# RWKV vector work set beside the low-rank products, and cross-attention head norms beside the queries' product, in a hybrid decoder step

## The diff under test

In the low-rank stage the decay product of a tile and the `a` product of the same tile alternate, span by span, so that neighbours contract opposite halves of the partitions. DVE scales and squares the keys at this stage's start, and scans and corrects the decays as their sigmoids come. The vectors stage begins with the head sums of those squares; ACT loads one table that has both Ln and Exp at its start. DVE subtracts the decays right after the bonus product.

`head_norms` is gone as a stage. Key squares go to ACT behind each key tile of the memory product, pairs of squares are added by POOL, and PE's sums of keys, the transposes of values and the sums of two query heads stand behind units 0, 1, 2, 4 and 6 of the queries' product. The other two heads' sums follow it. ACT and DVE take query squares, inverse roots and scalings tile by tile, POOL adds the two squares of a head. SP loads the keys of samples 4 and 5 after the memory product, between the weights of the queries' product, and four more after its last unit; the store of normed keys moves ahead into this stage. The order of the samples' keys becomes 4, 5, 0, 1, 2, 3, 6, 7 everywhere.

```diff
+KEY_ORDER = (4, 5, 0, 1, 2, 3, 6, 7)
...
     def out_memory_query(self, i):
...
             def _(sp):
                 sp.dma_start(rows, self.d["mem"]).then_inc(self.inputs_loaded[0].sem, 16)
+                self.feed(sp, xq.at + SLOTS)
+                self.tile_done(sp, legs[1], 15)
+                sp.wait_ge(self.scale_ready.sem, norm.scale + 1)
+                for b0 in KEY_ORDER[0:2]:
+                    self.load_keys(sp, i, b0)
                 self.feed(sp, xo.at + SLOTS)
+                self.tile_done(sp, legs[2], KT - 1)
+                for b0 in KEY_ORDER[2:6]:
+                    self.load_keys(sp, i, b0)
+                self.store(sp, self.d[f"p_mv{i}"], kv[:, KT:])
+                sp.wait_ge(self.keys_scaled.sem, self.keys_scaled.at(1))
+                self.store(sp, self.d[f"p_mk{i}"], kv[:, 0:KT])
...
             def _(pe):
+                def key_sums():
+                    pe.wait_ge(self.keys_added.sem, self.keys_added.at(4))
+                    for h in range(4):
+                        ins = nc.tensor.matmul(self.ps[:, 4 + h // 2, (h % 2) * MEM:(h % 2 + 1) * MEM], self.const("ones"),
+                                               sqk[:, 2 * h], start=True, stop=True)
+                    ins.then_inc(self.keys_summed.sem, 1)
+
+                def value_tiles(m):
+                    if m == 0:
+                        pe.wait_ge(self.scale_ready.sem, norm.scale + 1)
+                        for o in (14, 15):
+                            self.tile_read(pe, legs[1], o)
+                    else:
+                        pe.wait_ge(self.keys_scale.sem, self.keys_scale.at(1))
+                    for j in range(KT):
+                        ins = nc.tensor.transpose(self.ps[:, 6 - 2 * m + j // 4, (j % 4) * P:(j % 4 + 1) * P],
+                                                  kv[:, KT + j, m * P:(m + 1) * P], self.const("ident"))
+                    ins.then_inc(self.values_turned.sem, 1)
+
+                def head_sums(h):
+                    pe.wait_ge(self.head_added.sem, self.head_added.at(h + 1))
+                    if h < 2:
+                        pe.wait_ge(self.values_kept.sem, self.values_kept.at(h + 1))
+                    else:
+                        pe.wait_ge(self.head_scale.sem, self.head_scale.at(h - 1))
...
-                self.product(pe, legs[2], self.x_ready(pe, norm))
+                self.product(pe, legs[2], self.x_ready(pe, norm), {
+                    0: key_sums, 1: lambda: value_tiles(0), 2: lambda: value_tiles(1), 4: lambda: head_sums(0),
+                    6: lambda: head_sums(1)})
+                head_sums(2)
+                head_sums(3)
...
             def _(act):
+                def query_square(o):
+                    self.tile_read(act, legs[2], o)
+                    if o >= 4:
+                        act.wait_ge(self.head_summed.sem, self.head_summed.at(o // 2 - 1))
+                    nc.scalar.activation(sqq[:, o % 4], q[:, o], ACT.Square).then_inc(self.head_squared.sem, 1)
...
+                query_square(0)
+                query_square(1)
+                value_kept(0)
+                value_kept(1)
+                query_square(2)
+                query_square(3)
+                query_square(4)
+                head_scale(0)
+                query_square(5)
+                query_square(6)
+                head_scale(1)
+                query_square(7)
+                head_scale(2)
+                head_scale(3)
...
             def _(dve):
...
                     self.scaled_tile(dve, legs[2], norm, o, self.tile_pair(q, o))
+                    if o == 2:
+                        key_tiles()
+                    if o == 6:
+                        head_tiles(0)
+                for h in range(1, 4):
+                    head_tiles(h)
...
     def rwkv_low_rank(self):
...
             def _(dve):
                 for j in range(4):
-                    dve.wait_ge(self.scalar_out.sem, self.scalar_out.at(2 + j))
-                    nc.vector.tensor_scalar(c[:, self.C_W + j], c[:, self.C_W + j], -float(np.exp(-0.5)), None, ALU.mult)
+                    ins = nc.vector.tensor_scalar(kk[:, j], k[:, j], self.param("k_k")[:, j:j + 1], None, ALU.mult)
+                self.dve.step(ins)
+                self.dve.step(nc.vector.tensor_tensor(sq, kk, kk, ALU.mult))
+                scan = self.cst[:, SCAN64_AT:SCAN64_AT + T]
+                for j in range(4):
+                    dve.wait_ge(self.scalar_out.sem, self.scalar_out.at(2 + 2 * j))
+                    self.dve.step(nc.vector.tensor_scalar(lw[:, j], lw[:, j], -float(np.exp(-0.5)), None, ALU.mult))
+                    self.dve.step(nc.vector.tensor_tensor_scan(cw[:, j], scan, lw[:, j, 0:T], 0.0, ALU.mult, ALU.add))
...
             def _(pe):
                 pe.wait_ge(self.scalar_out.sem, self.scalar_out.at(1))
-                for n in range(12):
-                    if n >= 4:
-                        pe.wait_ge(self.scalar_out.sem, self.scalar_out.at(n - 2))
...
+                for j in range(4):
+                    if j >= 2:
+                        pe.wait_ge(self.scalar_out.sem, self.scalar_out.at(2 * j - 1))
                     for s, (lo, hi) in enumerate(self.SPANS):
...
+                        for x, rows in enumerate((slice(0, 64), slice(64, P))):
+                            ins = nc.tensor.matmul(self.ps[:, 2 * ((2 * j + x) % 4) + s, 0:HALF], wa2[rows, j * P:(j + 1) * P],
+                                                   c[rows, RWA, lo:hi], start=True, stop=True)
...
     def rwkv_vectors(self):
...
             def _(act):
+                self.ln_exp()
+                act.wait_ge(self.tensor_out.sem, self.tensor_out.at(1))
+                self.act.step(nc.scalar.activation(self.eight(bon), banks, ACT.Ln, bias=self.eps))
+                self.act.tell(nc.scalar.activation(bon, bon, ACT.Exp, scale=-0.5), self.scalar_out)
                 act.wait_ge(self.vector_out.sem, self.vector_out.at(1))
-                self.act.tell(nc.scalar.activation(wa, kk, ACT.Square), self.scalar_out)
...
             def _(pe):
-                self.head_sums(pe, wa, self.scalar_out, 1)
-                pe.wait_ge(self.scalar_out.sem, self.scalar_out.at(2))
-                self.head_sums(pe, wc, self.vector_out, 2)
+                self.head_sums(pe, bon)
+                pe.wait_ge(self.scalar_out.sem, self.scalar_out.at(1))
+                pe.wait_ge(self.vector_out.sem, self.vector_out.at(1))
+                self.head_sums(pe, wc)
...
-        self.head_norms(0)
```

More of the change, by code:

```diff
@@ L616, in _, with value_kept, head_scale @@
                 self.product(pe, legs[1], mem_ready, {1: lambda: self.norm_sums(pe, norm)})
-                self.product(pe, legs[2], self.x_ready(pe, norm))
+                self.product(pe, legs[2], self.x_ready(pe, norm), {
[3 more added lines that the diff above has]
+                head_sums(3)
             @block.scalar
             def _(act):
+                def query_square(o):
[3 more added lines that the diff above has]
+                    nc.scalar.activation(sqq[:, o % 4], q[:, o], ACT.Square).then_inc(self.head_squared.sem, 1)
+                def value_kept(m):
+                    act.wait_ge(self.values_turned.sem, self.values_turned.at(m + 1))
+                    nc.scalar.activation(vm[:, m], self.banks(6 - 2 * m, 2), ACT.Copy).then_inc(self.values_kept.sem, 1)
+                def head_scale(h):
+                    act.wait_ge(self.head_summed.sem, self.head_summed.at(h + 1))
+                    if h >= 2:
+                        act.wait_ge(self.head_scaled.sem, self.head_scaled.at(h - 1))
+                    out = r[:, h % 2]
+                    self.act.step(nc.scalar.activation(out.rearrange("p (s n) -> p s n", s=2), self.pair(head_bank[h]), ACT.Ln,
+                                                       bias=self.eps, scale=1.0 / 256))
+                    nc.scalar.activation(out, out, ACT.Exp, scale=-0.5).then_inc(self.head_scale.sem, 1)
                 self.ln_exp()
@@ L639, in _ @@
                         self.product_read[o % 2].sem, 1)
+                    if o < KT:
+                        self.tile_read(act, legs[1], o)
+                        nc.scalar.activation(sqk[:, o], kv[:, o], ACT.Square).then_inc(self.keys_squared.sem, 1)
                     if o == 1:
                         self.norm_scale(act, norm)
+                act.wait_ge(self.keys_summed.sem, self.keys_summed.at(1))
+                flat = rk.rearrange("p h m -> p (h m)")
+                self.act.step(nc.scalar.activation(flat, self.banks(4, 2), ACT.Ln, bias=self.eps, scale=1.0 / 256))
+                nc.scalar.activation(flat, flat, ACT.Exp, scale=-0.5).then_inc(self.keys_scale.sem, 1)
+                query_square(0)
[12 more added lines that the diff above has]
+                head_scale(3)
             @block.gpsimd
@@ L1210, in rwkv_low_rank @@
         wa2, g2 = self.param("wa2"), self.param("g2")
```

(20 more changed lines are left out.)

193 lines of the change are left out of this document (82 added, 111 removed).

## What the kernel has to compute

```
w_log = -jax.nn.softplus(-(p['rwkv_w0'] + jnp.tanh(rw) @ p['rwkv_w2'])) - 0.5
decay = jnp.exp(-jnp.exp(w_log))
a = jax.nn.sigmoid(p['rwkv_a0'] + ra @ p['rwkv_a2'])
g = jax.nn.sigmoid(rg) @ p['rwkv_g2']
kk = l2norm((rk * p['rwkv_k_k']).reshape(hs)).astype(f32)
k2 = rk * (1.0 + (a - 1.0) * p['rwkv_k_a'])
```

```
k = rmsnorm(kv[..., :D_MODEL].reshape(b, l, X_HEADS, X_HEAD), xk_norm)
q = rmsnorm((h @ w_xq).reshape(b, t, X_HEADS, X_HEAD), xq_norm)
```

## The kernel as it stood

| | |
|---|---|
| median of 3 runs | 2300.88 us (2298.97 to 2304.31) |
| the profiled execution's own time | 2306.49 us |
| its span, first to last instruction | 2304.7 us |
| mean granted TensorE clock | 0.924 |

### One profiled run, no edit

One profiled execution on the slowest core, in us unless ns is written; L12 is line 12 of the kernel. 1 busy time (PEld: TensorE's weight loads), 2 busy tenths in 40 slices (PEclk: granted clock), 3 DMA queues, 4 the chain that ended last, 5 costly groups with the idle time before them and its releaser, 6 DMA issues. The chain is left out here.

```text
span 2304.7 us, 40520 instructions
## 1 busy us (share of the span) xinstructions
PE 2063.6 (90%) x17929; PEld 1925.3 (84%) x17929; DVE 1221.7 (53%) x1499; ACT 488.4 (21%) x783; POOL 186.9 (8%) x177
## 2 busy tenths in 40 slices
PE   7998558869988999999999979766599899999999
PEld 7998438759975999999999955466599669999999
DVE  5874364348533655554467445254584346555532
ACT  2221524132032211110011034431420322111000
POOL 2111012003000100000110000011120001000000
PEclk9998667789999999999999989777899999999999
DMA  4222000013463222232222240200233722222321
GB/s 178 83 83 68 18 19 4 1 37 104 147 232 152 92 91 91 90 99 98 78 86 91 91 150 1 83 2 5 92 129 128 298 80 90 91 91 91 115 88 62
DMA packets 52400, 209.11 MB, mean 91 GB/s; under 512 B 6450, under 2 KB 7090, under 8 KB 46258
## 3 DMA queue, kind: packets, MB, share of 16 engines
q1 hardware_dynamic: 52274, 207.30, 25.9%
HBM read 193.88 MB, written 13.40 MB: 90 GB/s over the span
## 5 line engine op out<-in xcount | busy, mean ns | idle before, releaser
L401 PE MATMUL ps<-mx_hi,w_hi 128*128 128x260 f32 x2560 | 520.5, 285 | 15.8 <-DVE w_lo L378 9.5
L401 PE MATMUL ps<-mx_hi,w_lo 128*128 128x260 f32 x2560 | 517.7, 284 | 0.0
L401 PE MATMUL ps<-mx_lo,w_hi 128*128 128x260 f32 x2560 | 517.4, 284 | 0.0
L401 PEld LDWEIGHTS ps<-mx_hi,w_hi 128*128 128x128 f32 x2560 | 396.8, 189 | 19.9 <-DVE w_lo L378 9.7
L401 PEld LDWEIGHTS ps<-mx_hi,w_lo 128*128 128x128 f32 x2560 | 396.9, 189 | 0.0
L401 PEld LDWEIGHTS ps<-mx_lo,w_hi 128*128 128x128 f32 x2560 | 396.2, 189 | 0.0
L376 DVE CAST w_hi<-w 128x1024 fp32r<-128x1024 f32 (+1 forms) x256 | 188.8, 737 | 307.1 <-PE ps L401 300.0
L378 DVE TENSOR_TENSOR w_lo<-w,w_hi 128x1024 fp32r<-128x1024 f32 (+1 forms) x256 | 329.5, 1287 | 8.8
L401 PE MATMUL ps<-hid_hi,w_hi 128*128 128x260 f32 x704 | 141.8, 283 | 0.0
L401 PE MATMUL ps<-hid_hi,w_lo 128*128 128x260 f32 x704 | 141.7, 283 | 0.0
L401 PE MATMUL ps<-hid_lo,w_hi 128*128 128x260 f32 x704 | 141.3, 282 | 0.0
(11 more groups left out here) (477 smaller groups left out, 2864.4 us busy)
## 6 DMA issues: line engine op xcount, KB each, us to landing
w<-in_w_gu SPq DMA_DIRECT2D x88, 512.0 KB, 3.2
w<-in_w_in SPq DMA_DIRECT2D x56, 512.0 KB, 3.3
w<-in_w_down SPq DMA_DIRECT2D x32, 704.0 KB, 4.0
w<-in_w_xkv SPq DMA_DIRECT2D x32, 512.0 KB, 3.2
scr<-in_mem_k SPq DMA_DIRECT2D x10, 1024.0 KB, 9.7
scr<-in_mem_v SPq DMA_DIRECT2D x10, 1024.0 KB, 11.2
w<-in_w_out SPq DMA_DIRECT2D x16, 512.0 KB, 3.3
w<-in_w_xq SPq DMA_DIRECT2D x16, 512.0 KB, 3.3
```

What stands on the lines that cost most here:

```text
L401: ins = nc.tensor.matmul(self.ps[:, 2 * (o % 2) + s, 0:b - a], w[:, k, :], v[:, x, a:b], start=first, stop=last)
```

## Timing with the edit

New time over old: 0.9842, so faster.

The changed kernel takes 2264.02 us (median of 4 runs, 2259.12 to 2268.38), the kernel before 2299.93 beside it (2296.79 to 2304.31): a ratio of 0.9842, 95% interval 0.9815 to 0.9869. Run again on another chip it took 2267.39 (2264.82 to 2270.18) beside 2298.10: 0.986, 0.9845 to 0.9876. So the kernel is faster by 31 to 36 us, and 2266 was forecast. Three of the forecast's steps came out otherwise than it said, with opposite signs.

The account below looks back on a forecast made before the run. PE, busy 90% of the span, was taken as the bound, each barrier-separated stage costing whatever ends last. Gains 4.7 + 15.9 + 6.8 + 7.9 = 35.3 gave 2271 from 2306.5 and 2265.6 from the median 2300.88: 2266, range 2259 to 2276.

Parts of the forecast that it names:

- Low-rank stage: Stage before the vectors stage: alternating row halves shorten it by 4.7 us, DVE's copies ending at 266.0 instead of 270.74.
- the two halves run side by side: Low-rank stage: eight 64-row products overlap when opposite halves are queue neighbours, 6.9 us in place of 12.6.
- Vectors stage: RWKV vectors stage: falls from 42.7 to 26.8 us, gain 15.9, or 12.3 at the other bound.
- so I take 1.0: first sums to S+3.8: Vectors stage, S its start: PE at full clock, so the first head sums take 3.6 us.
- DVE does not wait: Vectors stage: second head sums done by at most S+15, so DVE never waits for them.
- The forecast's other bound: Vectors stage all at clock 0.5: head sums 7.2 us each, DVE waits 3.6, gain 12.3.
- Queries' product and norms: Query product and head norms: 20.7 us removed, 5.5 inserted, 7.4 tail, 1.0 clock; gain 6.8 in layer 0, 7.9 in layer 1.
- the rival of the other side: Query product: inserted PE items wait and hold up the queue, 29 us a layer if all five do, 2324; chance 0.04.
- clock allowance: Tail behind the last scaled query tile: 1.0 us a layer added for small sums at half clock, 2.7 as bound.
- I count nothing: Attention: eighth key lands near 683, PE wants it at 684, so no cost; late stores cost at most 2.5 a layer.
- the rival's mechanism: Attention, late eighth key: PE waits because the stores land later, total 2268 to 2271; chance 0.09.
- the forecast's own signs of being wrong: Wrong if DVE idles over 1 us in the vectors stage, or PE idles inside the query product or at the eighth key.

Follow-up runs that it names:

- with the stores ahead: Changed kernel, with stores of memory values and keys issued inside the queries' product, ahead of the four last key loads: 2264.85 us (0.9853).
- a shorter tail alone: Changed kernel, with the last query head's two squares added on PE by accumulation, not on POOL: 2268.65 us (0.9861).
- the two edits together: Changed kernel, with stores ahead of the four key loads and PE adding the last head's squares: 2258.63 us (0.9815), again 2257.99 (0.9824).

## Afterwards

### Why the forecast held, step by step

**Low-rank stage: right, in size and in order.** The copies were to end near 266.0 on the time axis of before, in which the stage's first instruction began at 246.86: 19.1 after it. They end 19.2 after it (246.50 to 265.70). The step "the two halves run side by side" is shown by the same 32 records in 12.67 and 6.35 us. That PE's full-height products came faster than forecast (3.77 for 6.9, at the full clock) changed nothing, as the forecast had said, since DVE ends the stage.

**Vectors stage: the mechanism right, its clock wrong.** DVE's own line is 27.3 without a wait, 26.8 and half a microsecond of barrier forecast. The step that failed is "so I take 1.0: first sums to S+3.8", with "DVE does not wait". The clock rose earlier than before, as argued, but fell again at 265.3, while PE stood from 260.5 to 266.2 and DVE copied; that the standing is the cause, no run shows. The first sums took 6.68, and DVE waited 2.2. The forecast's other bound, 3.6 of waiting at 7.2 us each, follows the law found above (14.4 - 10.9 = 3.5). Seven profiles of kernels with these same two stages gave 27.3 three times and 28.9 to 29.5 four times, so the term should have been a range from 13.7 to 15.9, with its lower end the likelier.

**Queries' product and norms: right in kind, too small.** Insertions 5.16 for the 5.5 forecast, with none waiting, and so the rival of the other side didn't come. The tail took 7.15 and 6.86 for 7.4 and 1.0 of clock allowance: POOL's add 1.73 for 2.0, the handovers and the barrier some 0.6 for 1.0, while the half clock cost only the last sums some 0.5 (1.43 for 0.9). That leaves 1.3 of layer 0's 9.7 and 0.45 of layer 1's 10.3. Layer 0's lies ahead of the queries: its out projection began with 3.1 us at the half clock (494.3 to 497.4), and before with 6.1 (512.1 to 518.2), which costs PE half of the difference, 1.5.

**The eighth key: the step "I count nothing" failed.** Six transfers, 2.44 us apart, were to land about 18.4 us after the last query tile; the eighth key was issued 20.0 after it, in both layers. In layer 0 the fourth and the sixth landed 3.9 and 3.8 us behind the one before, as one of six had before the change (3.7). And the shorter tail made PE want it sooner. PE waited 1.2 and 2.3 us, within the bound of 2.5 given for it: the rival's mechanism came, and what it cost was covered by what the tail gave. The experiments show it from both sides: with the stores ahead the wait is gone, with a shorter tail alone it is 3.75 in layer 1, above every other profile (in layer 0 1.83, no longer than the 1.80 of the changed kernel's repeat).

**Why the total held.** Two of the forecast's own signs of being wrong came: DVE idled over 1 us in the vectors stage, and PE at the eighth key. Still the table's named rows come to -35.5, and the forecast's sum to -35.3: the vectors stage 2.1 less than forecast and the second attention 3.0 worse, the two products with norms 2.9 and 2.4 better. That is partly luck of signs. The remaining 2.8 of the span belongs to unchanged stages: the first of the stick-breaking stages takes 14.62 in most profiles and 16.2 in three, the kernel before among them, with the same instructions; what follows the second attention takes 431.0 in five profiles and 1.5 more in seven. Which of such levels an execution takes can't be forecast from one profile, and no run here settles what sets it. They may be why the changed kernel's medians differ by 3.4 us between two sessions, which no run shows; edits worth one or two us are read here from stages.

### What to carry to other kernels

When a stage loses its bound, look for the next wait twice: at the engine that now ends it, and at the buffers that come free later than the work now wants them; here neither a shorter norms' tail nor the stores ahead of the loads moved the median by itself, and the two edits together gave some 6 us by the stages. A store that frees a buffer belongs in the queue ahead of the loads that don't need that buffer. For small sums between larger steps, work out at which total duration the waiting begins, and price both ends of the clock, instead of choosing one.

### What the runs showed of the hardware

**Row halves.** Products that contract opposite halves of the partitions begin 7 ns apart when they are neighbours in the queue, and the pair takes the time of one: 0.43 us a pair of records at the half clock. Where the halves meet in the kernel before, records of rows 64 to 127 even began (256.16) ahead of three of rows 0 to 63 that stand before them in the queue (256.59 to 257.45).

**The clock.** In the kernels with paired products the clock rose to full 4.0 to 5.6 us after the first of them began; in the three with single halves in a row it rose after 15.8 to 18.2 us, and PE was busy without a gap for 12.5 us at 0.5. Where it falls again differs between executions of one kernel: the first head sums took 6.62 and 5.44 us in two runs of the kernel with both edits. The Trainium skill (TensorE: Matmul & The Clock Gate, Part 1: The HAM clock gate) says that the count of slow products varies from run to run since the watch on PE's activity runs freely. That it varies, these two runs agree; why, no run here shows.

**POOL beside DVE.** POOL's add of 520 columns takes 1.30 us in the product, with DVE idle, and 1.73 in the tail, where DVE scales heads beside it; the scaling pair that begins under the add takes 1.75 in place of 1.42:
```profile
642.91 1.75 DVE L781 SCALAR_TENSOR_TENSOR c<-c,par 128x520 f32<-128x520 f32 x2 [0.62 <-ACT c L704]
```
All of that lies in the pair's first scaling, 1.08 in place of 0.75; one that was running when the add began kept its 0.75. The Trainium skill (GPSIMD Engine Reference, 1. Specifications) says that POOL's paths to SBUF are shared with DVE, and contended when DVE reads two inputs from it. Both slowed here. With PE adding instead, DVE's pair took 1.43.
